# Routing on un-normalised rows in one core's attention and mixture-of-experts layer

## The chip, the cores and the metric

The kernel runs on one core of a Trainium2 chip. Its engines work side by side and wait for each other by semaphores: TensorE (PE in the profile) for matrix products, VectorE (DVE), ScalarE (ACT), GpSimd (POOL), and SyncE (SP), which here only issues transfers. Weights and activations move between DRAM and on-chip memory by 16 DMA engines. Products land in PSUM, eight banks of 512 f32 columns. The metric is the device time of one execution in microseconds; the time before is the median of three runs, 981.4 us (980.87 to 981.65).

## The reference

One trunk layer over 512 tokens of width 1024, all in float32:

```
h   = LN_in(x)
mix = two attentions of 8 heads each (forgetting, stick-breaking), up-projected,
      merged with sigmoid gates, then  merged @ w_out
h   = LN1(alpha*h + mix)                         # gain ln1_g, bias ln1_b
g   = h @ w_group + b_group ;  group = argmax(g) # 4 groups
e   = (h @ w_expert_router + b)[8 experts of that group]
the two largest e are the token's experts; gate = p_group * renormalised p_expert
ffn = sum over the two of gate * (silu(h @ w1[x]) * (h @ w3[x])) @ w2[x]
out = LN2(alpha*h + ffn)
```

There are 32 experts, each with w1 and w3 of 1024x512 and w2 of 512x1024. Tokens are sorted to experts, so which rows an expert gets is known only after the routing.

## The kernel before, in words

The program is one instruction stream per engine, written out by hand; the order of each stream and the semaphores are all that sets the order of the work. Tokens lie in four tiles of 128 rows (TT = 4), the width in eight slices of 128 (KT = 8).

*Mixer.* Eight rounds of attention (a pair of heads each, four query blocks `u`), then the up-projections, the merge, and the output projection. Where a product must be nearly exact it is split: a factor is cut into a high part in fp32r (ScalarE copies it) and a low part (VectorE or GpSimd subtracts), and three fp32r products are summed (`split_product`). In the last round ScalarE, VectorE and GpSimd also split the factors of what follows: `sticks_lo` makes ys_lo (L925), `wout_lo` makes some slices of wo_lo (L920), GpSimd makes wus_lo (L560) and three slices of wo_lo (L564).

*Output projection, LN1, routing.* `project_out(t)` is 2 x 24 products per tile (L1377 to L1379). VectorE adds the result to alpha*h (L1045), takes moments, normalises (L867), multiplies by ln1_g and adds ln1_b (L1051, L1052). Only then TensorE transposes the finished row tile (`turn_h1`, L1424) and multiplies it with the routing weights, padded to 128 columns (`route`, L1435). These are placed between the projections of later tiles; for the last two tiles they come behind the last projection. After all four tiles VectorE chooses group and experts for all of them at once (`first_max`, L1072 to L1076), TensorE counts each token's rank in its expert (L1456), VectorE turns ranks into slots (64 per expert, overflow blocks behind) and into one-hot matrices `oh` (L1140, L1143).

*Parts and gather.* ScalarE interleaves the finished rows (L772), GpSimd cuts them into three bf16 parts (L574 to L579). An expert's rows are gathered by products of these parts with the one-hot matrix (L1464): three parts x four tiles x eight slices for a group of four experts with 256 columns. The first group is gathered in pieces of 64, 64 and 128 columns, expert by expert. ScalarE and VectorE copy the result to `xg` (L792, L1172).

*Experts.* Groups of four, eight groups, and rarely more for overflow. Per expert: W1 and W3 products (L1495), silu and multiplication, two transposes (L1514), W2 product (L1526), and a store to DRAM by slot. The next group's gather is spread between them. SP loads W1 and W3 into two pairs of buffers and W2 into four; each refill (L433, L437) waits for the product that last read the buffer. Before the first refill eight matrices can be loaded ahead: two early, four after the last output projection, one after the last routing product, one after GpSimd's parts (its buffer holds the interleaved rows). In the last group before the change SP issues the W1 and W3 of the last two experts behind all W2.

*End.* GpSimd gathers each token's two rows from DRAM, TensorE sums them with the residual, LN2 follows, SP stores the output.

Of the kernel before, what the change touches and what calls it, by code (L numbers as in the profile page):

```python
# [26 lines left out]
ALU = mybir.AluOpType  # L27
# [39 lines left out]
PART_STEPS = 10  # L67
# [27 lines left out]
def build(nc, x, ln_in_g, ln_in_b, w_in, b_forget, w_up_fox, w_up_sb, w_out, ln1_g, ln1_b,  # L95
          w_group, b_group, w_expert_router, b_expert_router, w1, w3, w2, ln2_g, ln2_b, out):
    ctx = ExitStack()
    with ctx:
# [43 lines left out]
        parts = at("parts", b1 + 16 * KB, [P, 3, TT, D], BF16)  # L142
# [3 lines left out]
        wr = at("wr", b2 + 8 * KB, [P, KT, P])  # L146
# [11 lines left out]
        oh = at("oh", b3 + 16 * KB, [P, TT, QB * CAP], BF16)  # L158
        hp = [at(f"hp{t}", r[5] + 4 * KB * t, [P, KT, P]) for t in range(TT)]
        silu = at("silu", b3 + 18 * KB, [P, 2 * P])  # L160
        hm = at("hm", b3 + 19 * KB, [P, 2 * P])
        hmT = at("hmT", b3 + 20 * KB, [P, 2, P])
        ysb = at("ysb", b3 + 22 * KB, [P, 2, S])
        rt = [at(f"rt{n}", b3 + 26 * KB + 512 * n, [P, TT, E]) for n in range(8)]
        ovc = at("ovc", b3 + 30 * KB, [P, MAXOV, E])
        cnt8 = at("cnt8", b3 + 18 * KB, [P, E, 8])
        ehot = at("ehot", b3 + 19 * KB, [P, TT, E], BF16)
        b4 = b3 + 32 * KB
        rows = at("rows", b4, [P, 2, D])
        ys_hi = at("ys_hi", b4, [P, PAIRS, S], F32R)  # L170
# [42 lines left out]
        rest = sm("rest", [P, D // 4])  # L213
# [5 lines left out]
        ioi = at("ioi", cur - QB * CAP * 4, [P, QB * CAP], I32)  # L219
# [5 lines left out]
        ps = ctx.enter_context(nc.psum_tensor("ps", [P, 8, S], F32))  # L225
        fdram = nc.dram_tensor("forget_sums", (NH, S), F32, kind="Internal").ap()
# [81 lines left out]
        h1_ok = sem("h1_ok")  # L308
        h1t_mm = sem("h1t_mm")
# [3 lines left out]
        part_s = sem("part_s")  # L313
        wr_ok = sem("wr_ok")
        hp_ok = sem("hp_ok")
# [46 lines left out]
        def _(sp):  # L362
# [21 lines left out]
            sp.dma_start(rows[:, 1, :], ln_in_b.partition_broadcast(P)).then_inc(rows_in[0], 16)  # L384
            for c, done in ((Q, q_mm), (K, k_mm), (V, v_mm)):
                sp.wait_ge(done, 1)
                load_raw(c, P + c * DH)
# [54 lines left out]
            sp.dma_start(rows[:, 0, :], ln1_g[0].partition_broadcast(P)).then_inc(rows_in[1], 16)  # L442
            sp.dma_start(rows[:, 1, :], ln1_b[0].partition_broadcast(P)).then_inc(rows_in[1], 16)
            load_w13(0, 0, 0)
            sp.wait_ge(wr_ok, 1)
            sp.dma_start(wr[:, :, 0:NG], w_group[0].rearrange("(k p) c -> p k c", p=P)).then_inc(wr_in, 16)
            sp.dma_start(wr[:, :, NG:NR], w_expert_router[0].rearrange("(k p) c -> p k c", p=P)).then_inc(wr_in, 16)
            sp.wait_ge(o_mm, 2 * TT)
# [18 lines left out]
            with sp.Fori(0, MAIN - 1) as g:  # L467
# [16 lines left out]
            with sp.Else():  # L484
                sp.nop()
            for n in range(2):

                sp.wait_ge(y_out[n], groups * (QB * 48) + 16)
# [12 lines left out]
        def _(pool):  # L501
# [26 lines left out]
            pool.tensor_scalar(gw4[:], io[:, 0:4], float(QB), None, ALU.mult).then_inc(consts, 1)  # L528
            pool.dma_start(rbias[:, 0:NG], b_group[0].partition_broadcast(P)).then_inc(rb_in, 16)
# [36 lines left out]
            pool.wait_ge(up_mm, KT)  # L566
            pool.memset(wr[:], 0.0).then_inc(wr_ok, 1)

            pool.wait_ge(mg, KT)
            pst = Steps(pool, part_s)  # L570
            for t in range(TT):
                pool.wait_ge(hp_ok, t + 1)
                whole = hp[t][:].rearrange("p k q -> p (k q)")
                pst.done(pool.tensor_copy(parts[:, 0, t, :], whole))  # L574
                pst.done(pool.tensor_tensor(parts[:, 1, t, :], whole, parts[:, 0, t, :], ALU.subtract))
                for c in range(0, D, D // 4):
                    q = slice(c, c + D // 4)
                    pst.done(pool.tensor_tensor(rest[:], whole[:, q], parts[:, 0, t, q], ALU.subtract))
                    pst.done(pool.tensor_tensor(parts[:, 2, t, q], rest[:], parts[:, 1, t, q], ALU.subtract))  # L579

# [6 lines left out]
            for t in range(TT - 1):  # L587
                pool.wait_ge(fin_v, t + 1)
                pool.tensor_tensor(h[:, t, :], h[:, t, :], rows[:, 1, :], ALU.add).then_inc(fin_p, 1)
# [3 lines left out]
        def _(act):  # L593
# [80 lines left out]
            def attend(j, it, fox, last):  # L674
# [3 lines left out]
                for u in range(TT):  # L678
# [48 lines left out]
                    elif u == 2:  # L727
# [3 lines left out]
                        act.wait_ge(s_prob, 8 * PAIRS)  # L731
                        act.wait_ge(pt_mm, 8 * it + 6)
                        for k in WO_DVE:
                            act.activation(wo_hi[:, k, :], wout[:, k, :], ACT.Copy).then_inc(wo_h, 1)
# [17 lines left out]
            for k in WO_LATE:  # L752
                act.activation(wo_hi[:, k, :], wout[:, k, :], ACT.Copy).then_inc(wo_h, 1)
# [7 lines left out]
            def h1t_copy(t):  # L761
                if t > 0:
                    act.wait_ge(r_mm, t)
                for c in range(2):
                    act.wait_ge(h1t_mm, 2 * t + c + 1)
                    act.activation(h1T[:, 4 * c:4 * c + 4, :], ps[:, 4 + c, :].rearrange("p (k c) -> p k c", c=P),
                                   ACT.Copy).then_inc(h1t_a, 1)

            def interleave(t):

                act.wait_ge(h1_ok, t + 1)
                act.activation(hp[t][:].rearrange("p k q -> p q k"), h[:, t, :].rearrange("p (q k) -> p q k", k=KT),  # L772
                               ACT.Copy).then_inc(hp_ok, 1)

            for t in range(TT):
                rsqrt(TT + t, t)
                if t > 0:
                    h1t_copy(t - 1)
                    interleave(t - 1)
            h1t_copy(TT - 1)  # L780
            interleave(TT - 1)

# [4 lines left out]

            def xg_copy(done, n, cols, copied):

                act.wait_ge(done, n)  # L790
                for b in range(0, 4, 2):
                    act.activation(xg[:, 2 * b:2 * b + 2, cols],  # L792
                                   ps[:, b, :].rearrange("p (k c) -> p k c", k=2)[:, :, cols],
                                   ACT.Copy).then_inc(copied, 1)
# [790 lines left out]
```

## Time and profile before

| | |
|---|---|
| median of three runs | 981.4 us |
| profiled execution | 981.07 us |
| its span, first to last instruction | 979.5 us |
| busy: TensorE, VectorE, ScalarE, GpSimd | 886.5, 388.0, 217.0, 187.7 us |
| mean granted TensorE clock | 0.982 |
| bytes moved by DMA | 258.57 MB |

The sliced part of the page shows two halves. In the first 430 us TensorE is busy and DMA is not; from about 437 us DMA stands at nine tenths and more, but for one slice, until 930 us. Between the two there is a stretch in which VectorE is full and TensorE nearly idle, with a lower granted clock. A time in a row is counted from the start of the span. "x16" counts instructions; a line ends in what released the engine if it sat idle before. TensorE's matmuls are pipelined, so the spacing of their starts is their price, not the length of one.

### The profile page before, as it was taken

Reading aid. Unit: us, or ns where it says so; the run is one execution under the profiler, and the core shown is the slowest. Engines: PE = TensorE matmul, PEld = TensorE weight load, DVE = VectorE, ACT = ScalarE, POOL = GpSimd, SP = SyncE. Lnnn points to the kernel's source line nnn. Section 1 sums busy time; section 2 is a strip of 40 time slices with the busy share of each in tenths; the row PEclk is TensorE's granted clock in tenths of the full one; section 3 lists DMA queues with packets and bytes.
Section 4 is the critical chain, followed back from the end, with each engine's and each line's share of the span. In section 5 each row is a group of like instructions: output and inputs, shape, how many; then the busy total and the mean of one; then the engine's idle time right before and its main releaser. Section 6 shows DMA issues by size and latency. Waiting matters only on the chain.

```text
span 979.5 us, 14893 instructions
## 1 busy us (share of the span) xinstructions
PE 886.5 (91%) x5750; PEld 581.6 (59%) x5750; DVE 388.0 (40%) x797; ACT 217.0 (22%) x417; POOL 187.7 (19%) x129
## 2 busy tenths in 40 slices
PE   2799999999999989992899999999999999998884
PEld 2477777777777638882666655555555555553431
DVE  7537667666656597557312002020200202001017
ACT  2424344354243333122100001010100101001002
POOL 5414244234234250077000000000000000000023
PEclk9999999999999999997899999999999999999998
DMA  8063234632262520409799999999999999999924
GB/s 238 23 194 86 66 106 128 193 87 65 64 211 103 200 81 9 133 25 423 291 374 407 399 428 429 431 428 428 429 428 428 429 429 428 429 429 428 385 81 188
DMA packets 71570, 258.57 MB, mean 264 GB/s; under 512 B 9593, under 2 KB 50569, under 8 KB 59121
## 3 DMA queue, kind: packets, MB, share of 16 engines
q1 hardware_dynamic: 66224, 248.71, 64.5%
q10 hardware_dynamic: 4032, 5.18, 1.5%
q0 software_dynamic: 1280, 4.23, 1.2%
q8 instruction: 21, 0.34, 0.1%
q14 instruction: 13, 0.10, 0.0%
HBM read 250.82 MB, written 15.68 MB: 272 GB/s over the span
## 4 chain that ended last, share of the span: by engine, by line
PE 66%; DMA 23%; DVE 8%; ACT 1%; issue 1%; SPq 1%; POOL 0%; DVEq 0%; ACTq 0%; POOLq 0%
DMA ring<-in_w_dram 21%; PE ps L1495 15%; PE ps L1254 8%; PE ps L1255 7%; PE ps L1256 7%; PE ps L1526 6%; PE ps L1464 5%; PE ps L1283 2%; PE ps L1377 2%; PE ps L1378 2%; PE ps L1379 2%; PE ps L1292 2%; PE ps L1303 2%; PE ps L1320 2%; DVE ys_lo L925 1%
## 5 line engine op out<-in xcount | busy, mean ns | idle before, releaser
L1495 PE MATMUL ps<-ring,xg 128*64 128x256 f32 x2048 | 241.4, 389 | 18.3 <-DMA ring<-in_w_dram 17.6
L1495 PEld LDWEIGHTS ps<-ring,xg 128*64 128x64 f32 x2048 | 142.6, 134 | 124.5 <-DMA ring<-in_w_dram 35.3
L1181 DVE TENSOR_TENSOR hm<-silu,ps 128x256 f32<-128x256 f32 x32 | 13.5, 422 | 354.0 <-PE ps L1495 354.0
L1464 PE MATMUL ps<-oh,parts 128*128 128x256 bf16 (+2 forms) x960 | 95.9, 256 | 6.9 <-DVE oh L1143 6.9
L584 POOL DMA_INDIRECT yg<-y_by_slot,destu x8 | 7.7, 957 | 486.3 <-SPq L489 484.2
L1464 PEld LDWEIGHTS ps<-oh,parts 128*128 128x128 bf16 x960 | 77.3, 101 | 25.1 <-issue 18.4
L551 POOL TENSOR_TENSOR w_lo<-w_raw,w_hi 128x1024 fp32r<-128x1024 f32 x21 | 55.0, 2621 | 120.9 <-ACT w_hi L607 120.9
L815 ACT ACTIVATE ysb<-ps 128x512 f32<-128x512 f32 x32 | 19.1, 597 | 263.2 <-PE ps L1526 263.2
L1254 PE MATMUL ps<-hT_hi,w_lo 128*128 128x512 f32 x192 | 76.6, 399 | 0.0
L1256 PE MATMUL ps<-hT_hi,w_hi 128*128 128x512 f32 x192 | 74.9, 390 | 0.0
L1255 PE MATMUL ps<-hT_lo,w_hi 128*128 128x512 f32 x192 | 74.9, 390 | 0.0
L1526 PE MATMUL ps<-ring,hmT 128*64 128x512 f32 x256 | 58.5, 598 | 2.6 <-DVE hmT L1187 2.6
L1526 PE MATMUL ps<-w,hmT 128*64 128x512 f32 x256 | 58.5, 598 | 1.0 <-DVE hmT L1187 1.0
L1254 PE MATMUL ps<-hT_hi,g_lo 128*128 128x512 f32 x128 | 50.8, 397 | 0.0
L1255 PE MATMUL ps<-hT_lo,g_hi 128*128 128x512 f32 x128 | 49.9, 390 | 0.0
L1256 PE MATMUL ps<-hT_hi,g_hi 128*128 128x512 f32 x128 | 49.9, 389 | 0.0
L551 POOL TENSOR_TENSOR g_lo<-g_raw,g_hi 128x1024 fp32r<-128x1024 f32 x14 | 37.0, 2643 | 59.5 <-ACT g_hi L607 59.5
L988 DVE COPY probT<-ps 128x512 f32<-128x512 f32 (+3 forms) x32 | 15.7, 491 | 80.1 <-PE ps L1292 80.1
L1256 PEld LDWEIGHTS ps<-hT_hi,w_hi 128*128 128x128 f32 x192 | 36.0, 188 | 7.6
L1255 PEld LDWEIGHTS ps<-hT_lo,w_hi 128*128 128x128 f32 x192 | 36.1, 188 | 6.9
L1254 PEld LDWEIGHTS ps<-hT_hi,w_lo 128*128 128x128 f32 x192 | 36.1, 188 | 6.9
L975 DVE TENSOR_TENSOR_SCAN left<-left,zero 128x512 f32<-128x512 f32 (+3 forms) x32 | 39.5, 1276 | 0.0
(224 smaller groups left out, 1197.5 us busy)
## 6 DMA issues: line engine op xcount, KB each, us to landing
ring<-in_w_dram SPq DMA_DIRECT2D x80, 2048.0 KB, 21.9
w<-in_w_dram SPq DMA_DIRECT2D x16, 2048.0 KB, 22.9
w_raw<-in_w_in_dram SPq DMA_DIRECT2D x24, 512.0 KB, 3.9
g_raw<-in_w_in_dram SPq DMA_DIRECT2D x16, 512.0 KB, 3.9
wout<-in_w_out_dram SPq DMA_DIRECT2D x1, 4096.0 KB, 12.8
y_by_slot<-ysb ACTq DMA_DIRECT2D x64, 64.0 KB, 6.6
h<-in_x_dram SPq DMA_DIRECT2D x4, 512.0 KB, 5.3
negf<-forget_sums SPq DMA_DIRECT2D x8, 256.0 KB, 4.3
```

The costliest lines, as they stand in the source:

```text
L551: pool.tensor_tensor(low[c], raw[c], high[c].bitcast(F32), ALU.subtract).then_inc(lo_ok[c], 1)
L975: marks[a] = own.mark(dve.tensor_tensor_scan(rev, rev, zero[:, :].to_broadcast([P, W]), 1.0, ALU.mult, ALU.add))
L1254: pe.matmul(ps[0:width, bank, :], low[c][:, k, :], hT_hi[:, k, :], start=(m == 0), stop=False)
L1255: pe.matmul(ps[0:width, bank, :], high[c][:, k, :], hT_lo[:, k, :], start=False, stop=False)
L1256: mm = pe.matmul(ps[0:width, bank, :], high[c][:, k, :], hT_hi[:, k, :], start=False, stop=(m == KT - 1))
L1283: pe.matmul(ps[:, a, 0:W], qT[own, i * P:(i + 1) * P], kT[own, 0:W], start=True, stop=True).then_inc(score, 1)
L1292: mm = pe.transpose(ps[:, 2 + a, s * P:(s + 1) * P], prob[:, a, s * P:(s + 1) * P], ident[:])
L1303: mm = pe.matmul(ps[64 * a:64 * a + 64, 4, i * P:(i + 1) * P], vp[:, s, 64 * a:64 * a + 64], probT[:, a, s * P:(s + 1) * P], start=(s == 0 ...
L1320: mm = pe.matmul(ps[:, bank, :], wupf[:, e, k * P:(k + 1) * P], yT[:, e, :], start=(e == 0), stop=(e == PAIRS - 1))
L1464: mm = pe.matmul(ps[:, dk // 2, (dk % 2) * 256 + cols.start:(dk % 2) * 256 + cols.stop], parts[:, c, t, dk * P:(dk + 1) * P], oh[:, t, col ...
L1495: mm = pe.matmul(ps[64 * half:64 * half + 64, 4 + c, 0:256], xg[:, k, q * CAP:(q + 1) * CAP], cols[:, k, half], start=(k == 0), stop=(k == ...
L1526: mm = pe.matmul(ps[64 * half:64 * half + 64, 7, :], hmT[:, k % 2, 64 * (k // 2):64 * (k // 2) + 64], w[:, k * D + half * S:k * D + half * ...
```

## The change

Routing works on rows before LN1's scale and shift. With mean m and inverse deviation r of a row, LN1(row) @ W equals r * (row @ (g*W)) - r * m * colsum(g*W) + b @ W. VectorE scales the routing weights once (`wrb` by ln1_b, `wr` by ln1_g, 36 columns, no padding), TensorE makes the column sums with a matrix of ones (`column_sums`), and `logits` puts mean and deviation on behind the product. So `turn_h1` waits only for the sum with the projection, half a tile at a time, and stands inside the next projection; for the last tile half of it stands inside its own.

Experts are chosen tile by tile (`choose`), ranks are counted tile by tile, and the one-hot matrix of expert 0 comes from the rank in it alone (`first_slots`). The rows are normalised without gain and bias (`xhat`), cut into two fp32r parts, the high one by ScalarE (`rows_hi`), the low one by VectorE (`rows_lo`); GpSimd has no part in it. The gather for expert 0 is begun for three tiles before the last has chosen. LN1's gain and bias are put on the gathered rows as scale and bias of the copy to `xg` (`affine`), and on the rows themselves for the residual (`gain_bias`), for the last two tiles inside expert 0. The gates are computed later.

In the last attention round the three early `sticks_lo` move ahead of a probability copy, and all wo_lo slices of VectorE move behind the attention. SP loads the routing weights first, LN1's rows into a buffer of their own, six matrices ahead and then W2 of expert 2 and, inside expert 0, of expert 3; LN2's rows come behind the last weights, and in the last group each expert's W1, W3 and W2 are asked for in turn. Four small loads of ln1_g and ln1_b are added at the start.

```diff
-WO_POOL, WO_DVE, WO_LATE = (0, 1, 2), (4, 5), (3, 6, 7)
+WO_POOL, WO_DVE = (0, 1, 2), (3, 4, 5, 6, 7)
+FIRST_EARLY, FIRST_LATE = (0, 1, 2, 3, 4, 6), (5, 7)
-        parts = at("parts", b1 + 16 * KB, [P, 3, TT, D], BF16)
+        pa_hi = [at(f"pa_hi{t}", b1 + (16 + 4 * t) * KB, [P, D], F32R) for t in range(TT)]
-        w2buf = [ring[2], ring[5], at("w2_2", b1, [P, UNIT]), at("w2_3", b2 + 8 * KB, [P, UNIT])]
+        w2buf = [ring[2], at("w2_1", b1, [P, UNIT]), at("w2_2", b2 + 8 * KB, [P, UNIT]), ring[5]]
...
             load_w13(1, 1, 0)
+            load_w2(1, 1)
+            sp.wait_ge(r_mm, TT)
+            sp.wait_ge(ga0_mm, 1)
+            sp.wait_ge(dest_ok, 1)
             load_w2(2, 2)
-            sp.wait_ge(h1_ok, TT)
-            sp.dma_start(rows[:, 0, :], ln2_g[0].partition_broadcast(P)).then_inc(rows_in[2], 16)
-            sp.dma_start(rows[:, 1, :], ln2_b[0].partition_broadcast(P)).then_inc(rows_in[2], 16)
-            sp.wait_ge(r_mm, TT)
-            load_w2(3, 3)
-            sp.wait_ge(part_s, PART_STEPS * TT)
-            load_w2(1, 1)
+            for q in range(QB):
+                refill_w13(q, q + 2, q % 2)
+                sp.wait_ge(ye_mm, q + 1)
+                load_w2(q + QB, q)
+                if q == 0:
+                    sp.wait_ge(h1_ok, TT)
+                    load_w2(3, 3)
...
-            for q in range(QB - 2):
-                refill_w13(QB * (MAIN - 1) + q, QB * (MAIN - 1) + q + 2, q % 2)
+            for n in range(E - 2 * QB, E - 2):
+                refill_w13(n, n + 2, n % 2)
+                if n + 2 >= E - QB:
+                    sp.wait_ge(ye_mm, n + 3 - QB)
+                    load_w2(n + 2, (n + 2) % QB)
...
+                    if last and u == 2:
+                        for e in range(PAIRS - 1):
+                            sticks_lo(e)
                     dve.wait_ge(pt_mm, 8 * it + 2 * u + 2)
...
+            for t in range(TT):
+                seen = [add_out(t, 0)]
+                if t > 0:
+                    rows_lo(t - 1)
+                    if t > 1:
+                        first_slots(t - 2)
+                    chosen = choose(t - 1)
+                    if t < TT - 1:
+                        gain_bias(t - 1)
+                seen.append(add_out(t, 1))
+                variance(t, seen)
+                if t == TT - 1:
+                    first_slots(t - 1)
+                xhat(t)
+            chosen = choose(TT - 1)
+            rows_lo(TT - 1)
+            first_slots(TT - 1)
...
+            for t in range(TT):
+                project_out(t, 0, range(0, 4))
+                if t > 0:
+                    turn_h1(t - 1, 0)
+                    turn_h1(t - 1, 1)
+                    if t > 1:
+                        rank(t - 2)
+                project_out(t, 0, range(4, KT))
+                if t > 0:
+                    route(t - 1, 0)
+                    route(t - 1, 1)
+                project_out(t, 1, range(0, 4))
+                if t == TT - 1:
+                    turn_h1(t, 0)
+                project_out(t, 1, range(4, 6))
+                if t == TT - 1:
+                    route(t, 0)
+                project_out(t, 1, range(6, KT))
+                if t == 0:
+                    column_sums()
+            turn_h1(TT - 1, 1)
+            rank(TT - 2)
+            route(TT - 1, 1)
...
+            for t in range(TT - 1):
+                for dk in FIRST_EARLY:
+                    gather_first(t, dk)
...
-                for c in range(3):
+                for c, part in enumerate((pa_hi, pa_lo)):
                     mm = pe.matmul(ps[:, dk // 2, (dk % 2) * 256 + cols.start:(dk % 2) * 256 + cols.stop],
-                                   parts[:, c, t, dk * P:(dk + 1) * P], oh[:, t, cols],
-                                   start=(t == 0 and c == 0), stop=(t == TT - 1 and c == 2))
+                                   part[t][:, dk * P:(dk + 1) * P], oh[:, t, cols],
+                                   start=(t == 0 and c == 0), stop=(t == TT - 1 and c == 1))
```

## Rows read from the trace of the kernel before

**Rows 1.** Stretches: busy time (count) per engine, granted clock, DMA share, GB/s.

```profile
472.00:478.00 6.00, 5.30 (x53) 4.02 (x52) 0.73 (x4) 1.36 (x3) 0.00 (x0) 0.93 0.01 5
478.00:545.00 67.00, 65.51 (x636) 42.51 (x634) 11.34 (x32) 6.87 (x16) 0.00 (x0) 1.00 0.96 381
545.00:928.00 383.00, 362.03 (x2730) 204.05 (x2728) 47.40 (x120) 32.00 (x64) 0.00 (x0) 1.00 1.01 428
928.00:930.00 2.00, 2.00 (x16) 0.92 (x14) 0.00 (x0) 0.60 (x1) 0.00 (x0) 1.00 0.17 74
```

**Rows 2.** Timeline of SP's queue: start, length, engine, line, transfer, count.

```profile
437.62 0.34 SPq L433 DMA_DIRECT2D ring<-in_w_dram  x1
...
477.17 3.82 SPq L433 DMA_DIRECT2D ring<-in_w_dram  x2
...
505.83 0.33 SPq L437 DMA_DIRECT2D ring<-in_w_dram  x1
```

**Rows 3.** Chain of waits, before expert 0: start, length, engine, output, line.

```profile
467.16 5.29 PE ps L1464 x96
...
473.14 7.47 PE ps L1495 x64
```

**Rows 4.** Chain of waits, last experts.

```profile
920.08 3.87 PE ps L1495 x32
...
929.19 7.27 PE ps L1495 x64
...
938.06 3.68 PE ps L1526 x16
```

**Rows 5.** Timelines of VectorE, GpSimd and TensorE, end of the last attention.

```profile
352.44 8.36 DVE L925 TENSOR_TENSOR ys_lo<-yT,ys_hi 128x512 fp32r<-128x512 f32 x3
...
368.25 0.69 DVE L925 TENSOR_TENSOR ys_lo<-yT,ys_hi 128x512 fp32r<-128x512 f32 x1
...
352.38 7.87 POOL L564 TENSOR_TENSOR wo_lo<-wout,wo_hi 128x1024 fp32r<-128x1024 f32 x3 [4.40 <-ACT wo_hi L730]
...
366.49 0.44 PE L1303 MATMUL ps<-probT,vp 128*64 128x128 f32 x4 [3.44 <-DVE probT L988]
```

**Rows 6.** Stretch behind the idle time of group 5 (columns as in group 1).

```profile
366.50:370.50 4.00, 4.00 (x13) 3.06 (x14) 3.62 (x6) 3.50 (x5) 0.00 (x0) 0.57 0.31 131
```

**Rows 7.** Timeline of TensorE, output projection.

```profile
390.34 0.39 PE L1377 MATMUL ps<-wo_hi,mg_lo 128*128 128x512 f32 x1
...
412.10 1.03 PE L1424 MATMUL ps<-ident,h 128*128 128x128 f32 x8
...
423.87 1.95 PE L1435 MATMUL ps<-wr,h1T 128*128 128x128 f32 x16
...
437.43 1.95 PE L1435 MATMUL ps<-wr,h1T 128*128 128x128 f32 x16
```

**Rows 8.** TensorE's weight loads by form: count, busy us, mean ns, idle before.

```profile
L1495 PEld LDWEIGHTS ps<-ring,xg 128*64 128x64 f32 x2048 | 142.6, 134 | 124.5 <-DMA ring<-in_w_dram 35.3 <-issue 9.1 <-ACT xg L792 0.8
...
L1464 PEld LDWEIGHTS ps<-oh,parts 128*128 128x128 bf16 x960 | 77.3, 101 | 25.1 <-issue 18.4
...
L1379 PEld LDWEIGHTS ps<-wo_hi,mg_hi 128*128 128x128 f32 x64 | 12.0, 188 | 2.5
```

**Rows 9.** Timeline of TensorE, gathers of 64, 128 and 256 columns.

```profile
480.54 2.97 PE L1464 MATMUL ps<-oh,parts 128*128 128x64 bf16 x96
...
495.28 5.53 PE L1464 MATMUL ps<-oh,parts 128*128 128x128 bf16 x96
...
533.43 1.47 PE L1464 MATMUL ps<-oh,parts 128*128 128x256 bf16 x12
...
547.23 1.47 PE L1464 MATMUL ps<-oh,parts 128*128 128x256 bf16 x12
```

**Rows 10.** Timeline of VectorE, a wide and a small operation.

```profile
407.25 1.23 DVE L1052 TENSOR_TENSOR h<-h,rows 128x1024 f32<-128x1024 f32 x1
...
449.00 0.17 DVE L1072 TENSOR_REDUCE r<-lg 128x4 f32<-128x16 f32 x1
```

More of the change, by code:

```diff
@@ L565, in _ @@
                                    ALU.subtract).then_inc(wo_l, 1)
[L566 to L579, printed above, removed]
             pool.wait_ge(stored, 1)
@@ L1187, in expert_group @@
                     dve.tensor_copy(hmT[:].rearrange("p j c -> p (j c)"), ps[:, 6, 0:2 * P]).then_inc(ht_ok, 1)
+                    if q == 0 and first:
+                        for t in range(TT - 2, TT):
+                            gain_bias(t)
                     if q == 1 and first:
@@ L1192, in expert_group @@
                     one_hot(own, g + 2)
-                    assert own.n == (2 * (TT + 1) if first else TT + 1)
-            xg_copy(ga0_mm, 1, slice(0, CAP), xg0_v)
+                    assert first or own.n == TT + 1
             expert_group(0, True, False)
@@ L1399, in _, with project_out @@
                 mm.then_inc(up_mm, 1)
-            def project_out(t):
+            def project_out(t, c, ks):
                 rows_ = slice(t * P, (t + 1) * P)
-                for c in range(2):
-                    cols = slice(c * S, (c + 1) * S)
+                cols = slice(c * S, (c + 1) * S)
+                if 0 in ks:
                     if t < 2:
@@ L1458, in _ @@
-            for s in range(TT):
-                mm = pe.matmul(ps[:, 7, 0:E], ones[:], ehot[:, s, :], start=(s == 0), stop=(s == TT - 1))
-            mm.then_inc(rank_mm, 1)
+                for k in ks:
+                    if t == 0 and c == 0:
+                        if k == 0:
+                            pe.wait_ge(wo_l, KT)
+                        pe.wait_ge(mg, k + 1)
+                    mm = split_product(2 * (t % 2) + c, (mg_hi[:, k, rows_], mg_lo[:, k, rows_]),
+                                       (wo_hi[:, k, cols], wo_lo[:, k, cols]), k == 0, k == KT - 1)
@@ new lines, in project_out, with column_sums @@
+                if KT - 1 in ks:
+                    mm.then_inc(o_mm, 1)
+            def column_sums():
+                pe.wait_ge(consts, 10)
+                pe.wait_ge(wr_ok, 2)
+                for side, weights in enumerate((wrb, wr)):
+                    for k in range(KT):
+                        mm = pe.matmul(ps[:, 6, 64 * side:64 * side + NR], onesf[:], weights[:, k, :],
+                                       start=(k == 0), stop=(k == KT - 1))
+                mm.then_inc(prep_mm, 1)
@@ new lines, in turn_h1, with route @@
+            def turn_h1(t, c):
+                pe.wait_ge(o_rd, 2 * t + c + 1)
+                if t > 0:
+                    pe.wait_ge(h1t_a, 2 * t + c - 1)
+                for k in range(4):
+                    mm = pe.transpose(ps[:, 4 + c, k * P:(k + 1) * P], h[:, t, (4 * c + k) * P:(4 * c + k + 1) * P],
+                                      ident[:])
+                mm.then_inc(h1t_mm, 1)
+            def route(t, c):
+                if c == 0:
+                    pe.wait_ge(prep_ok, 2)
+                    if t >= 2:
+                        pe.wait_ge(lg_ok, t - 1)
+                        pe.wait_ge(oh0_ok, t - 1)
+                pe.wait_ge(h1t_a, 2 * t + c + 1)
+                for k in range(4 * c, 4 * c + 4):
+                    mm = pe.matmul(ps[:, 6 + t % 2, 0:NR], h1T[:, k, :], wr[:, k, :],
+                                   start=(k == 0), stop=(k == KT - 1))
+                if c == 1:
+                    mm.then_inc(r_mm, 1)
@@ new lines, in rank, with gather_first @@
+            def rank(t):
+                pe.wait_ge(eh_ok, t + 1)
+                for s in range(t + 1):
+                    mm = pe.matmul(ps[:, 6 + t % 2, P + t // 2 * E:P + t // 2 * E + E], (tri if s == t else ones)[:], ehot[:, s, :],
+                                   start=(s == 0), stop=(s == t))
+                mm.then_inc(rank_mm, 1)
+            def gather_first(t, dk):
+                pe.wait_ge(oh0_ok, t + 1)
+                pe.wait_ge(pa_l, t + 1)
+                for c, part in enumerate((pa_hi, pa_lo)):
+                    mm = pe.matmul(first_place(dk), part[t][:, dk * P:(dk + 1) * P], oh0[:, t, :],
+                                   start=(t == 0 and c == 0), stop=(t == TT - 1 and c == 1))
+                return mm
@@ new lines, in _ @@
+            turn_h1(TT - 1, 1)
+            rank(TT - 2)
+            route(TT - 1, 1)
+            pe.wait_ge(o_rd, 2 * TT)
+            pe.wait_ge(h1t_a, 2 * TT)
+            for t in range(TT - 1):
+                for dk in FIRST_EARLY:
+                    gather_first(t, dk)
+            pe.wait_ge(eh_ok, TT)
+            for s in range(TT):
+                pe.matmul(ps[:, 7, 64:64 + E], ones[:], ehot[:, s, :], start=(s == 0), stop=(s == TT - 1))
+            rank(TT - 1)
+            for dk in FIRST_EARLY:
+                gather_first(TT - 1, dk)
@@ L1531, in expert_group @@
                     if first and q == 1:
-                        pe.wait_ge(xg_a, 2)
-                        pe.wait_ge(xg_v, 2)
-            pe.wait_ge(part_s, PART_STEPS * TT)
-            pe.wait_ge(oh0_ok, TT)
-            for dk in range(KT):
-                mm = gather(dk, slice(0, CAP))
-            mm.then_inc(ga0_mm, 1)
+                        pe.wait_ge(xg_a, 4)
+                        pe.wait_ge(xg_v, 4)
             expert_group(0, True, False)
```

366 lines of the change are left out of this document (198 added, 168 removed).

## Prediction

> **What bounds the kernel now.** I read the sliced page first: DMA is a third to a half busy for 430 us and then stands at nine tenths up to 930 us. From there on the kernel is a stream of expert weights, and its end is the start of that stream, plus its bytes, plus its holes, plus what TensorE must still do once the last byte is there. The table of stretches gives the holes [rows 1]: 428 GB/s between 545 and 928 us, a share of 0.01 in the 6.0 us from 472 to 478 us, 0.96 in the 67 us behind it. So the holes are 5.9 us and about 2.7 us. At 428 GB/s one matrix of 2.1 MB takes 4.9 us and one expert, three matrices and its stores, about 15.0 us. TensorE's own period for an expert, between two equal gathers, is 13.8 us (547.23 - 533.43) [rows 9]: it is faster than the stream, if only by 1.2 us.
>
> The queue of SP says why the holes are there [rows 2]. Of the eight matrices that fit ahead, four wait for the last matmul of the output projection and two for what follows it; SP issues the first of them at 437.62 us (I call this point T0). The next refill needs expert 0's first product, at 477.17 us, long after those six have landed. The chain says what lies between T0 and expert 0 [rows 3]: LN1 of the last tile, routing in VectorE, the first gather at 467.16 us, expert 0 at 473.14 us, T0 + 35.5. The other small hole, before 505.83 us, is W2 of expert 5, waiting for expert 1 to end.
>
> The tail is the third thing [rows 4]. The stream ends by 928 to 930 us [rows 1], but expert 31's products start at 929.19 and its last at 938.06 for 3.68 us: 941.7, which is 13.7 us behind the last byte, because the last bytes are W1 and W3 of expert 31 and TensorE is still at expert 30 when they land.
>
> **The change part by part.** The sum is made against the profiled execution: 981.07 us, with a span of 979.5; the median of the runs is 0.3 us above it.
>
> *End of the last attention.* VectorE needs 8.36 us for three subtractions of ys_lo, of which one by itself takes 0.69 (the fourth, at 368.25), since GpSimd runs three subtractions of wo_lo in the same time [rows 5]. Then two of wo_lo stand in front of the last probability copy, and TensorE idles 3.44 us at 366.49. The change puts the three ys_lo ahead of GpSimd's work (3 x 0.61, done at 352.3) and both wo_lo behind the copy. What is late next: the four short masks of the last row now meet GpSimd. In rows 5 VectorE gets one such operation through per GpSimd operation, so three of the four are done when GpSimd stops at 360.25, and the rest (about 1.4 us) ends at 361.8 against 362.7. Values then start near 363.0 instead of 366.49: 3.5 us. Behind the idle time the granted clock was 0.57 for 4.0 us, close to the 1.2 GHz level [rows 6]; that cost 4.0 x 0.43 = 1.7 us and goes with the idle time. Together -5.2. Bounds: -1, if the masks wait as long as the ys_lo did; -6. The Trainium skill, "SBUF — State Buffer", SBUF: two separate sides, has it that a VectorE operation with two SBUF inputs and a GpSimd operation take the shared ports in turn, each for a whole instruction. By that rule moving ys_lo alone is no gain where the masks inherit the wait; the trace agrees that it is one in turn, and the masks are counted so above.
> GpSimd's ten operations per tile for the three bf16 parts go altogether; of the stream, only W2 of expert 1 waited for them.
>
> *The output projection.* Before, 390.34 to 437.43 is 47.1 us: 192 products at 0.2265 = 43.5, two transposed tiles at 0.8 to 0.9 and one routing product at 1.78 [rows 7]. After, three and a half transposed tiles (3.0), three and a half routing products and 16 column sums lie in front of T0. Routing drops from 128 to 36 columns. No row has 36: a lower bound is 36/128 of 0.111 us per record, an upper one is the same 0.111. I take the upper one, because the weight load of a 128-column f32 operand is what stays (next paragraph): 3.5 x 1.78 = 6.2 for routing, 32 records x 0.111 = 3.5 for the sums, 0.2 for two rank counts. 12.9 against 3.5: +9.4, with a low end of +5. VectorE must keep up: per tile two sums with PSUM and their statistics 2.7 (0.69 and 0.65 each), low part 1.2, as other operations over 128x1024 [rows 10], or twice that for its strided read, first slots 0.5, choice 18 small operations at 0.2 to 0.25 (0.17 and a gap [rows 10]) about 4, gain and bias 2 x 1.23 [rows 10], statistics and normalising 2.5: 13.4 us against 13.5 on TensorE. That is a tie, and the transpose waits for VectorE in it; 0 to +4 us, I take 0, as the waits of one tile are taken up by the shorter last one. T0 becomes 437.4 - 5.2 + 9.4 = 441.6.
>
> *From T0 to expert 0.* Last sum and statistics 2.0, the inverse root on two engines 1.3, normalising 0.8, choice 4.0, low part 1.2 (beside TensorE's count), first slots 0.5: 9.8 us. Then 28 gathers of 64 columns at 0.11 = 3.1 and eight scaled copies shared by two engines 0.9: expert 0 starts at T0 + 13.8 = 455.4 against 473.14 before. The 36 other early gathers lie in the 5 us in which VectorE chooses. If the clock has fallen by then, the 28 take 6.
>
> *Price of a gather.* Two parts instead of three: 64 instead of 96 per group. bf16 cost 30 ns at 64 columns, 57 at 128 and 110 to 120 at 256 [rows 9]. A row in fp32r exists for 512 columns alone, 227 ns. The weight load of a bf16 tile is 101 ns on its own row, of an f32 or fp32r tile with 128 columns 188, of an f32 tile with 64 columns 134 [rows 8]: 54 ns for 64 more columns, so 107 for 128, and that is the spacing that 128-column f32 transposes and routing show (0.8/8 and 1.78/16 [rows 7]). Lower bound of a gather: 107 ns at 64, 128 and 256 columns alike; upper bound: the f32 price, 222 ns at 128 (two records) and about 440 at 256. I take 0.11, as 512 columns at 227 is one pass. So expert 0's gather goes from 2.9 to 7.0 us, expert 1's from 5.5 to 7.0, and an expert of later groups from 24 x 0.11 = 2.6 to 1.8: 13.0 us per expert.
> The Trainium skill, "TensorE: Matmul & The Clock Gate", Weight-path perf modes — Fast Weight Load (FWL) and DoubleRow, says that only operands that are not FP32 have the fast weight load, and LDWEIGHTS there is columns / 1.2 ns. By that rule two 4-byte parts with 64 columns cost more than three bf16 parts did; the rows agree, 188 against 101.
>
> *The stream.* Four matrices follow T0 (19.6 us, to T0 + 21), W2 of expert 2 follows the first gather (issued near 457.5, lands at 467.7), W13 of expert 2 is asked for at 459.5. Nothing is left of the hole of 5.9. From expert 0's start the queue holds 12.2 us and six matrices (29.4): 41.6 us, and expert 1 ends after 20 + 20 = 40. The 2.7 of the small holes shrink; I leave 1.0 of them. The LN2 rows, 1 MB, leave the stream for its end: -2.4. GpSimd's ports and the four small LN1 loads fall into the idle DMA time from 25 to 44 us: nothing. End of the stream: 928.0 + 4.2 - 5.9 - 1.7 - 2.4 = 922.2.
>
> *Tail.* SP's last group now asks for W1, W3, W2 of each expert in turn, so that the last matrix is W2 of expert 31. With bytes at X + 4.9 each from expert 25 on and 13.0 us (12.6 without gather) on TensorE, experts 26 to 30 end at X + 24, 37, 50, 63, 75, expert 31's products at X + 83, its W2 lands at X + 83.3, and the last product ends at X + 88.2: 4.9 behind the last byte instead of 13.7, so -8.8. Bounds: 4.2 (W2 alone) and 13.7.
>
> Sum: the last product at 922.2 + 4.9 = 927.1 instead of 941.7, -14.6; the stores, the gather from DRAM and LN2 behind it stay. 981.1 - 14.6 = 966.5.
>
> **Rivals.**
> 1. *Short fp32r gathers cost the f32 price.* For: no row of 64 or 128 columns. Expert 1's gather is 14.2 us, expert 0's perhaps too; expert 1 ends 7 to 14 us later against a cover of 1.6, and the first gather takes 3 more. +5 to +9: about 973.
> 2. *Slower: 256 columns cost the f32 price as well.* 16 x 0.44 = 7.0 us per expert instead of 2.6: 18.2 us on TensorE against 15.0 of the stream, so TensorE sets the end. Experts 0 to 3 at 20, 27, 26, 26, 24 at 18.2, four at 12.6: 455.4 + 99 + 437 + 50 + 37.8 + 1.6 = 1081. It decides from 0.24 us per gather on. Against: 227 ns at 512.
> 3. *VectorE sets T0.* Low part at 2.3, choice at 5.5, the masks' wait unchanged: T0 + 4 to + 8, and the stream moves with it: about 973. For: the tie above.
> 4. *Order of the last loads pays nothing* (TensorE lags by an expert when the stream ends): 966.5 + 8 = 974.5. Against: 2 us per expert are caught up over 24 experts.
> 5. *Better:* routing and sums at the low bound, no lag: 961.
>
> **How the numbers follow.** Forecast 0.50 (own range 963 to 970); rival 1 0.15, rival 2 0.06, rival 3 0.12, rival 4 0.05, rival 5 0.09; not at all as it says, within 0.2% of before or slightly slower, 0.03. The range 957 to 976 holds all but rival 2, the last case and the outer ends of the others. The runs of before lie within 0.1%, so 0.2%, 2 us, can be told from no change. Faster 0.91, same 0.02, slower 0.07.
>
> **What would show it.** Right: the output projection's last product at 440 to 443 us; expert 0's first at 453 to 458; no slice under 0.9 DMA share behind T0; gathers spaced by 0.11 us; the last load W2, and the last product 4 to 6 us behind it. Wrong: gathers at 0.2 us or more, TensorE never waiting for a load, holes behind expert 1, transposes that wait for VectorE by more than 2 us per tile.

## The result and the profile after

The changed kernel takes 975.33 us (median of 4 runs, 974.65 to 976.05) against 981.13 (980.26 to 981.65) for the kernel before on the same chip: a ratio of 0.9942, with a 95% interval of 0.9925 to 0.9959. That is 5.8 us less, where 14.6 less were forecast. The profiled execution takes 976.05, with a span of 974.3.

**End of the last attention**, against [rows 5, 6]. Timelines of VectorE, GpSimd and TensorE, and one stretch of TensorE's table (busy time and count per engine, granted clock, DMA share, GB/s):

```profile
350.11 1.88 DVE L950 TENSOR_TENSOR ys_lo<-yT,ys_hi 128x512 fp32r<-128x512 f32 x3
...
352.19 7.07 POOL L600 TENSOR_TENSOR wo_lo<-wout,wo_hi 128x1024 fp32r<-128x1024 f32 x3 [4.39 <-ACT wo_hi L751]
...
356.98 2.43 DVE L994 TENSOR_TENSOR left<-left,upto 128x128 f32<-128x128 f32 x1
359.33 0.28 DVE L996 TENSOR_TENSOR beta<-beta,keep 128x128 f32<-128x128 f32 x1
...
362.41 0.44 PE L1404 MATMUL ps<-probT,vp 128*64 128x128 f32 x4 [0.47 <-DVE probT L1013]
...
362.40:366.40 4.00, 3.99 (x20) 3.20 (x21) 3.61 (x6) 3.48 (x5) 0.00 (x0) 1.00 0.90 356
```

ys_lo has gone ahead of GpSimd's work. Of the last masks, the first shown still waits its turn (2.43 us) and the next, behind GpSimd's last operation, is free (0.28). TensorE's idle time is 0.47 us instead of 3.44, and the clock behind it is 1.00.

**Output projection**, against [rows 7, 10]. Timelines of TensorE and, last, VectorE:

```profile
384.69 0.39 PE L1478 MATMUL ps<-wo_hi,mg_lo 128*128 128x512 f32 x1
...
395.58 1.87 PE L1526 MATMUL ps<-wrb,onesf 128*128 128x36 f32 x16
397.28 2.26 PE L1526 MATMUL ps<-wr,onesf 128*128 128x36 f32 x16
...
400.77 0.63 PE L1478 MATMUL ps<-wo_hi,mg_lo 128*128 128x512 f32 x1
401.20 0.63 PE L1479 MATMUL ps<-wo_lo,mg_hi 128*128 128x512 f32 x1
...
432.93 0.66 PE L1535 MATMUL ps<-ident,h 128*128 128x128 f32 x4 [1.06 <-DVE h L1067]
...
436.31 1.87 PE L1547 MATMUL ps<-wr,h1T 128*128 128x36 f32 x16
...
438.33 2.22 DVE L1088 TENSOR_TENSOR pa_lo<-h,pa_hi 128x1024 fp32r<-128x1024 f32 x1 [0.41 <-ACT pa_hi L789]
```

It starts 5.65 us earlier, and then takes 60.5 us up to SP's first issue behind it (445.18) instead of 47.3. Right behind the column sums the products start 0.43 us apart instead of 0.23, and a transpose waits 1.06 us for VectorE.

**From there to expert 1**, against [rows 3]: the chain of waits (start, length, what).

```profile
453.11 2.05 DVE pa_lo L1088
...
455.57 6.20 PE ps L1564 x28
461.85 1.30 ACT xg L809 x4
463.20 9.26 PE ps L1640 x64
472.45 9.37 PE ps L1609 x64
...
483.33 5.72 PE ps L1671 x16
```

The clock in the same time, from the table of stretches, and gathers of 64 columns before and after it falls, then of 128 and 256 ([rows 9]):

```profile
446.00:449.50 3.50, 2.82 (x27) 2.71 (x27) 3.00 (x12) 1.14 (x4) 0.00 (x0) 1.00 0.95 318
449.50:463.00 13.50, 11.47 (x63) 11.22 (x62) 8.42 (x33) 3.33 (x7) 0.00 (x0) 0.52 1.01 430
...
472.00:476.50 4.50, 4.50 (x42) 4.12 (x37) 0.42 (x1) 0.00 (x0) 0.00 (x0) 1.00 1.03 441
476.50:487.00 10.50, 9.49 (x41) 6.64 (x42) 5.08 (x9) 1.29 (x4) 0.00 (x0) 0.54 0.44 187
...
448.24 0.28 PE L1564 MATMUL ps<-oh,pa_hi 128*128 128x64 f32 x1
448.35 0.28 PE L1564 MATMUL ps<-oh,pa_lo 128*128 128x64 f32 x1
...
455.81 0.40 PE L1564 MATMUL ps<-oh,pa_lo 128*128 128x64 f32 x1
456.02 0.40 PE L1564 MATMUL ps<-oh,pa_hi 128*128 128x64 f32 x1
...
496.51 0.28 PE L1609 MATMUL ps<-oh,pa_hi 128*128 128x128 f32 x1
496.62 0.28 PE L1609 MATMUL ps<-oh,pa_lo 128*128 128x128 f32 x1
...
559.95 0.28 PE L1609 MATMUL ps<-oh,pa_hi 128*128 128x256 f32 x1
560.06 0.28 PE L1609 MATMUL ps<-oh,pa_lo 128*128 128x256 f32 x1
```

At the full clock the gathers start 0.11 to 0.12 us apart at 64, 128 and 256 columns, as forecast. But twice, during 64-column gathers, the clock goes to 0.50 (1.2 GHz), and they are then 0.21 apart. It stays there for much of what follows: expert 0's first products (9.26 instead of 7.47 at the full clock) and its W2 products (5.72 instead of 3.65).

**The stream**, against [rows 1, 2]: SP's timeline and stretches of 1 us (the DMA share is the last number but one).

```profile
445.18 0.33 SPq L459 DMA_DIRECT2D ring<-in_w_dram  x1
...
489.09 0.80 SPq L463 DMA_DIRECT2D ring<-in_w_dram  x2
...
481.00:482.00 1.00, 1.00 (x6) 0.94 (x6) 0.15 (x1) 0.15 (x1) 0.00 (x0) 0.50 0.24 98
...
489.00:490.00 1.00, 1.00 (x12) 0.57 (x10) 0.00 (x0) 0.60 (x1) 0.00 (x0) 1.00 0.00 0
490.00:491.00 1.00, 1.00 (x12) 0.63 (x10) 0.00 (x0) 0.00 (x0) 0.00 (x0) 1.00 1.34 262
```

Expert 0 ends at 489.05. SP's next two loads wait for that end, and the stream has run dry at 481.3: it stands still until 490.0, for 8.7 us, where before it was 5.9.

**The tail**, against [rows 4]: the chain, and the last bytes.

```profile
904.60 23.09 DMA ring<-in_w_dram
...
927.73 3.87 PE ps L1640 x32
...
933.20 3.68 PE ps L1671 x16
...
930.00:934.00 4.00, 2.89 (x20) 1.36 (x18) 1.70 (x8) 0.00 (x0) 0.00 (x0) 1.00 0.68 281
```

TensorE now waits for the last matrices. The last product ends at 936.9, some 4 us behind the last bytes instead of 13.7, and 9.8 later than forecast.

### The profile page after: what moved, and what is told of

Read it like the earlier page. It is cut to its first block, busy times and chain, and to the rows that moved or that the text cites. A ratio compares the mean times of both kernels' runs of the same rounds, so it can differ in the third digit from the quotient of the medians.

```text
span 974.3 us, 14385 instructions
## 1 busy us (share of the span) xinstructions
PE 896.2 (92%) x5462; PEld 592.2 (61%) x5462; DVE 403.2 (41%) x872; ACT 226.2 (23%) x437; POOL 148.5 (15%) x89
## 4 chain that ended last, share of the span: by engine, by line
PE 64%; DMA 25%; DVE 7%; issue 1%; ACT 1%; SPq 1%; POOL 0%; DVEq 0%; ACTq 0%
DMA ring<-in_w_dram 24%; PE ps L1640 14%; PE ps L1355 8%; PE ps L1356 8%; PE ps L1357 8%; PE ps L1671 5%; PE ps L1609 4%; PE ps L1421 3%; PE ps L1384 2%; PE ps L1393 2%; PE ps L1404 2%; PE ps L1478 2%; PE ps L1480 2%; PE ps L1479 2%; DMA yg<-y_by_slot,destu 1%
## 5 line engine op out<-in xcount | busy, mean ns | idle before, releaser
L1609 PE MATMUL ps<-oh,pa_hi 128*128 128x256 f32 (+2 forms) x288 | 76.6, 301 | 0.0
L1609 PE MATMUL ps<-oh,pa_lo 128*128 128x256 f32 (+2 forms) x288 | 71.8, 285 | 0.0
L1609 PEld LDWEIGHTS ps<-oh,pa_hi 128*128 128x128 f32 x288 | 56.2, 195 | 11.3 <-issue 11.3
L1671 PE MATMUL ps<-ring,hmT 128*64 128x512 f32 x256 | 60.5, 616 | 2.1 <-DVE hmT L1287 2.1
L1609 PEld LDWEIGHTS ps<-oh,pa_lo 128*128 128x128 f32 x288 | 56.2, 195 | 0.0
```

The lines of the kernel that those rows point to most:

```text
L1609: mm = pe.matmul(ps[:, dk // 2, (dk % 2) * 256 + cols.start:(dk % 2) * 256 + cols.stop], part[t][:, dk * P:(dk + 1) * P], oh[:, t, cols], ...
L1671: mm = pe.matmul(ps[64 * half:64 * half + 64, 7, :], hmT[:, k % 2, 64 * (k // 2):64 * (k // 2) + 64], w[:, k * D + half * S:k * D + half * ...
```

## The experiments

The theory: 64-column fp32r gathers go along with a granted clock of half the rate; this makes expert 0 longer, its end comes after the stream has run dry, and the standstill eats what the tail gives. (The 64-column gathers of bf16 parts in the kernel before, 2.97 us for 96, stood at a clock of 1.00 [rows 1, 9], so the columns alone are not it.) The first rival puts the fall down to TensorE's idle times ahead of the gathers (0.78 us at 445.15, and 0.68 ahead of 447.33). The second holds that the standstill is no loss by itself. All edits are to the changed kernel; ratios are to the kernel before.

**Wider gather in expert 0 (c_wide).**

```diff
-                            mm = gather(dk, FIRST_COLS[q])
+                            mm = gather(dk, slice(CAP, QB * CAP) if q == 0 else FIRST_COLS[q])
```

> The first gather inside expert 0 takes 192 columns instead of 64 (the extra 128 are gathered again in expert 1): the same 64 products and the same 64 weight loads, three times the columns. Theory (the 64-column products let the granted clock fall, and the half clock then prices gather and W2): the clock stays at 1.00 through expert 0, the gather takes 64 x 0.114 = 7.3 us instead of 9.37, the W2 products 3.65 instead of 5.72, expert 0 ends 4.1 us earlier, near 485, and the kernel takes 971.2. Rival (the clock falls for another reason, as idle time before): gather 9.4 or longer, no gain, 975 to 978.

Measured: 971.54 us, 0.9889 [0.9873, 0.9906]. Stretch of the wide gather, and the W2 products behind it:

```profile
471.00:483.50 12.50, 11.26 (x86) 8.73 (x86) 5.36 (x10) 1.29 (x4) 0.00 (x0) 1.00 0.70 298
...
479.98 3.65 PE L1671 MATMUL ps<-ring,hmT 128*64 128x512 f32 x16 [1.24 <-DVE hmT L1287]
```

With three times the columns at the same number of products, the clock holds and W2 takes 3.65 us. Nothing ahead of the gather was changed, so for this fall the first rival is out. The other profiled executions agree: in all seven with the 64-column form inside expert 0 the gather takes 8.3 to 9.7 us, in all six with the 192-column form 7.34.

**Wider gathers ahead of expert 0 (d_dup).**

```diff
-                    mm = pe.matmul(first_place(dk), part[t][:, dk * P:(dk + 1) * P], oh0[:, t, :],
+                    mm = pe.matmul(ps[:, bank, col:col + 4 * CAP].rearrange("p (r c) -> p r c", c=CAP),
+                                   part[t][:, dk * P:(dk + 1) * P],
+                                   oh0[:, t, :].unsqueeze(1).to_broadcast([P, 4, CAP]),
```

> The gathers ahead of expert 0 read the same 64 one-hot columns four times over, 256 columns per product, with products, weight loads and all idle times ahead of them unchanged. Theory (narrow products): no fall of the granted clock at 450 us, the last 28 take 28 x 0.119 = 3.3 us instead of 6.2, expert 0's products 7.3 instead of 9.26, expert 0 ends 4.9 us earlier: 970.4. Rival (the idle times of TensorE between 445 and 448 us let the clock fall): 0.21 us per gather as now or more, 975 to 980.

Measured: 971.65, 0.9897 [0.9880, 0.9913]. Two stretches and expert 0's products:

```profile
447.00:453.00 6.00, 6.00 (x29) 6.00 (x29) 5.40 (x21) 2.09 (x1) 0.00 (x0) 0.50 1.01 431
453.50:473.00 19.50, 17.52 (x156) 14.18 (x155) 11.57 (x49) 3.27 (x8) 0.00 (x0) 1.00 1.01 430
...
460.50 7.47 PE L1643 MATMUL ps<-ring,xg 128*64 128x256 f32 x64 [1.44 <-ACT xg L809]
```

The expectation "no fall at 450 us" missed: the clock fell as early as 446.7, ahead of the wide gathers (from 447.54), so something that stands before them (idle times, transposes, 36-column routing) goes with a fall here; in the profiled execution of m_dup (below), with the same instructions up to there, it doesn't fall. Within the wide gathers it came back at 453.4, and the last 28 and expert 0's first products ran at the full clock. Expert 0's own 64-column gather, unchanged here, brings it to 0.50 again from 474. This execution took 968.0 us, the other three 971.6 to 972.9; what differs in those isn't seen.

**Idle times filled (a_fill).**

```diff
+            def filler():
+                for k in range(3):
+                    pe.matmul(ps[:, 0, :], pa_hi[0][:, k * P:(k + 1) * P], pa_hi[0][:, 0:S], start=True, stop=True)
+            filler()
             turn_h1(TT - 1, 1)
             rank(TT - 2)
+            filler()
             route(TT - 1, 1)
```

> The changed kernel with six extra fp32r products of 512 columns (0.227 us each) in TensorE's two idle times behind the output projection (0.78 us ahead of the last transposes, 0.68 ahead of the last routing); their results are not used. Theory (narrow products hold the clock down whatever stands before them): the clock falls within a few us of the 64-column gathers all the same, 975. Rival (the idle times bring it down, and the narrow gathers would not): the clock stays at 1.00 up to expert 0, the last 28 gathers take 3.1 us, expert 0's products 7.3, 970.4.

Measured: 974.78, 0.9939 [0.9923, 0.9955]. The stretches on both sides of the fall:

```profile
444.00:451.00 7.00, 6.90 (x57) 6.06 (x55) 5.97 (x23) 3.00 (x4) 0.00 (x0) 1.00 0.85 314
451.50:464.50 13.00, 8.99 (x48) 7.78 (x50) 8.25 (x32) 1.60 (x6) 0.00 (x0) 0.50 1.00 429
```

With TensorE busy for 6.90 of 7.00 us the clock falls all the same, 4 us into the 64-column gathers. Filling the idle times doesn't save it, so the first rival is out for the first fall as well, as far as one profile shows. The Trainium skill, "TensorE: Matmul & The Clock Gate", What's actually happening, says that the gate goes by how busy the engine has been of late; busy time as the profile counts it doesn't tell the two levels apart here.

**The standstill filled (e_order).** Gain and bias of tiles 2 and 3 move ahead of the copies of expert 0's gather on VectorE, and on SP:

```diff
-                sp.wait_ge(ye_mm, q + 1)
-                load_w2(q + QB, q)
                 if q == 0:
                     sp.wait_ge(h1_ok, TT)
                     load_w2(3, 3)
+                sp.wait_ge(ye_mm, q + 1)
+                load_w2(q + QB, q)
```

> VectorE puts gain and bias of the last two tiles ahead of its wait for expert 0's gather (done near 478 us instead of 488), and SP asks for W2 of expert 3 ahead of its wait for expert 0's end. TensorE's instructions and expert 0's end (489) are unchanged. Theory (the end of the kernel is the stream's end, and the 9 us in which the stream stands still from 481 to 490 us are lost in it): one matrix of 4.9 us falls into the hole, 970.4. Rival (behind expert 0 TensorE is what is late, and the stream only follows): no change, 975.3.

Measured: 974.68, 0.9925 [0.9897, 0.9954]: the rival's value, and an interval that holds the changed kernel's 0.9942 and, if barely, not the theory's 970.4. SP's timeline and two stretches:

```profile
476.56 11.59 SPq L463 DMA_DIRECT2D ring<-in_w_dram  x2
...
509.17 0.33 SPq L463 DMA_DIRECT2D w<-in_w_dram  x1
...
480.00:490.00 10.00, 8.99 (x42) 3.77 (x44) 1.43 (x5) 1.89 (x5) 0.00 (x0) 0.68 0.64 241
505.00:510.00 5.00, 5.00 (x26) 1.94 (x24) 1.86 (x6) 0.60 (x1) 0.00 (x0) 0.81 0.02 7
```

The share at 480 to 490 us rises from 0.13 to 0.64, and at 505 to 510, where it was 1.00, it is 0.02. W2 of expert 5 still waits for expert 1's end, at 509.17: the hole has only moved. A load issued earlier gains nothing here; what holds the stream is when experts 0 and 1 end on TensorE.

**One gather for experts 1 to 3 (a_merge).** FIRST_COLS is slice(CAP, QB * CAP), and expert 1 has neither gather nor copies:

```diff
-                    if first and q < 2:
-                        if q == 0:
-                            pe.wait_ge(oh_ok, TT)
+                    if first and q == 0:
+                        pe.wait_ge(oh_ok, TT)
                         for dk in range(KT):
-                            mm = gather(dk, FIRST_COLS[q])
+                            mm = gather(dk, FIRST_COLS)
```

> One gather of 192 columns inside expert 0 for experts 1 to 3, and none inside expert 1: as the run with 192 columns, and expert 1 is 64 products shorter as well (12.6 us instead of 20). Theory A (what is lost is the time in which the stream stands still, from the last landed matrix to SP's next issue at expert 0's end): expert 0 ends near 485, the stream stands still 4 us instead of 9, expert 1's end is early enough in either case: 970.5, 1 us below the run with 192 columns. Theory B (TensorE is late through expert 1, and the stream follows it): expert 1 ends at 498 instead of 509, 964.

Measured: 967.24, 0.9858 [0.9842, 0.9875], between the two. One stretch of it, and the same of c_wide:

```profile
505.00:510.00 5.00, 5.00 (x37) 3.81 (x37) 0.42 (x1) 0.00 (x0) 0.00 (x0) 1.00 1.03 442
```

```profile
505.00:510.00 5.00, 5.00 (x46) 3.04 (x44) 0.00 (x0) 0.98 (x2) 0.00 (x0) 1.00 0.84 298
```

Theory A left out the small standstills behind expert 1, which go too: from 505 to 545 us the stream moves 428 GB/s here and 395 in c_wide, worth some 3 us (an estimate from these two rates). Theory B asks too much, since from expert 1's end on the stream binds.

**The tail's order taken back (t_tail).** SP's loops of the last groups as before:

```diff
-            with sp.Fori(1, MAIN - 2) as g:
+            with sp.Fori(1, MAIN - 1) as g:
...
-            for n in range(E - 2 * QB, E - 2):
-                refill_w13(n, n + 2, n % 2)
-                if n + 2 >= E - QB:
-                    sp.wait_ge(ye_mm, n + 3 - QB)
-                    load_w2(n + 2, (n + 2) % QB)
+            for q in range(QB - 2):
+                refill_w13(QB * (MAIN - 1) + q, QB * (MAIN - 1) + q + 2, q % 2)
```

> The changed kernel with the old order of the last loads (all four W2 of the last group ahead of W1 and W3 of experts 30 and 31). Theory (the order pays as worked out): the last product ends 13 us behind the last byte instead of 4, +8.8: 984. Rival (order pays nothing because TensorE lags by an expert when the stream ends): 975.3.

Measured: 983.16, 1.0013 [1.0003, 1.0022]. The order is worth 7.8 us by the medians and 7.0 by the ratios, of the 8.8 forecast, and without it the change is no gain: all its other parts together lose about 1.3 us by the ratio.

**Column sums, and gain and bias (s_sums, s_sums5, m_dup, m_sums, m_gain, m_all).** m_dup is a_merge with d_dup, so no 64-column gather is left. s_sums and s_sums5 (the same kernel, in more runs) are the changed kernel with the sums alone; m_sums and m_gain add the sums, or gain and bias, to m_dup, and m_all adds both. The sums take wr and wrb, laid out as one tensor wr2, as one operand; gain_bias(0) and gain_bias(1) go from VectorE's loop over the tiles to its wait for expert 0's gather:

```diff
-                for side, weights in enumerate((wrb, wr)):
-                    for k in range(KT):
-                        mm = pe.matmul(ps[:, 6, 64 * side:64 * side + NR], onesf[:], weights[:, k, :],
+                for k in range(KT):
+                    mm = pe.matmul(ps[:, 6, 0:P].rearrange("p (s n) -> p s n", s=2)[:, :, 0:NR], onesf[:],
+                                   wr2[:, :, k * NR:(k + 1) * NR], start=(k == 0), stop=(k == KT - 1))
...
-                    if t < TT - 1:
-                        gain_bias(t - 1)
```

> The two sets of column sums as one moving operand of 72 columns: 8 f32 products (16 records) of 0.111 us instead of 16 (32 records), nothing else changed. Theory (TensorE's own work and its clock set the end of the output projection): 1.9 us instead of 3.8, and if the clock then does not fall behind them another 1.6 us: the first load behind the output projection is issued 1.9 to 3.5 us earlier, 971.8 to 973.4. Rival (VectorE's 13 to 15 us per tile set it): the transposes wait longer instead, 975.3.

> The 72-column sums alone in the changed kernel once more, with more rounds. If TensorE's sums are on the path: 973.5. If VectorE takes up what they save: 975.

> The merged gather of 192 columns together with the 256-column form of the gathers ahead of expert 0: no 64-column gather is left. Theory A (stream standing still between the last landed matrix at 481.4 and expert 0's end): expert 0 starts near 460.5 and ends near 480, the standstill is 0.5 us, 966. Theory B (TensorE late through expert 1): expert 1 ends near 492.5, 16 us earlier; by it the time falls until the stream binds, at about 960 to 964. If the clock falls all the same for the idle times before: about 970.

> The merged gather and the 256-column early gathers, with the 72-column sums alone. Theory (sums are work of TensorE ahead of the last matmul of the output projection): 16 records fewer at 0.111, and no fall of the clock behind them: 961.7 to 963.2. Rival (VectorE's work per tile is the limit and eats what TensorE saves): 965.

> The merged gather and the 256-column early gathers, with gain and bias of tiles 0 and 1 moved on VectorE behind expert 0's products, and the column sums as in the changed kernel. Theory (gain and bias hold up a transpose of the output projection): the waits of 1.06 and 0.19 us go, 963.8. Rival (they carry most of the 4.5 us between the two last runs): 961.

> The run before, with the 72-column sums, and with gain and bias of tiles 0 and 1 moved on VectorE from between two sums of the output projection to the wait for expert 0's gather. Theory (each term is its own): the first load behind the output projection 3 to 4.5 us earlier than in the changed kernel and nothing lost behind it: 962 to 963. Rival (the stream is not earlier, or a wait for h1 takes the place): 966.

| run | median us | ratio to before |
|---|---|---|
| s_sums | 975.03 | 0.9934 [0.9917, 0.9950] |
| s_sums5 | 973.03 | 0.9920 [0.9905, 0.9935] |
| m_dup | 965.03 | 0.9831 [0.9815, 0.9848] |
| m_sums | 962.98 | 0.9814 [0.9801, 0.9827] |
| m_gain | 962.62 | 0.9807 [0.9793, 0.9820] |
| m_all | 960.50 | 0.9785 [0.9768, 0.9801] |

The runs were not all made together, so the ratios are compared, at 981 us for 1. The first run of the sums shows 0.8 us against the changed kernel's 0.9942, within its interval; the second 2.2, and m_sums 1.7 against m_dup. Each of these intervals overlaps the one that it is compared with; together they put the sums on the path. Gain and bias give 2.4, more than the 1.06 us of wait that a transpose showed. Both together give 4.5 in m_all, clear of the intervals and about their sum. m_dup lies between its two theories, m_all 1.5 us below its own. SP's timeline and stretches of m_all:

```profile
440.05 0.33 SPq L460 DMA_DIRECT2D ring<-in_w_dram  x1
...
446.50:490.00 43.50, 38.10 (x302) 26.40 (x303) 29.33 (x80) 6.56 (x15) 0.00 (x0) 1.00 0.98 410
...
475.00:482.00 7.00, 7.00 (x62) 4.10 (x60) 2.04 (x2) 0.98 (x2) 0.00 (x0) 1.00 0.87 315
482.00:540.00 58.00, 56.89 (x427) 34.67 (x424) 11.30 (x31) 5.85 (x12) 0.00 (x0) 1.00 1.01 427
```

The stream starts 5 us earlier and has no hole but one of about a microsecond. At 960.5 us this kernel beats both.

The clock falls with wide gathers too, but for a shorter time. With 64 columns the last 28 early gathers take 6.2 us in all eight profiled executions that have them. With 256 they take 3.6 in four of five, and 5.12 in that of m_gain, where the clock falls within them, behind a wait of 2.04 us; m_dup has the same wait and no fall there. In m_all the clock is at 0.50 from 443.2 to 446.6, where the early gathers begin, and in m_dup, m_sums and m_gain for some 3 us behind expert 0's gather, so that W2 takes 5.3 us there. These falls last 3 to 7 us, those with the early 64-column gathers 14 to 20. What starts the short ones, and why the narrow gathers keep the clock down for so long, no run separates.

## Why the prediction was off

The sign held, the size did not. Step by step, in the prediction's order:

- *End of the last attention, -5.2*: 384.69 against 390.34 is -5.65. Right, by the steps given.
- *Output projection, +9.4*: measured +13.2. Routing at 1.70 us and sums at 3.8 were priced about right. Three things were not: the clock behind the sums (0.50 for 3.3 us, some 1.5 us; in other profiled executions, that of c_wide among them, it isn't there), the low part (2.22 us, taken as 1.2), and gain and bias standing ahead of a sum that TensorE waits for (2.4 by m_gain). VectorE took 15.0 us per tile (417.20 to 432.19, first sum to first sum) against the 13.4 added up. So the tie with VectorE, taken as 0, was a loss; rival 3 was right in kind. What the low part alone is worth no run shows. On the low part the Trainium skill, "SBUF — State Buffer", Door 1: The DMA port swizzle, says that each access that goes to a new 16-byte line pays a penalty; this operand strides by 32 bytes, and 2.22 us against 1.23 for a contiguous one of the same shape agrees.
- *From there to expert 0, 13.8*: measured 18.0. Of the 4.2 us too many, 3.1 are in the 28 gathers, 6.2 us instead of 3.1; most of the rest is the low part, 2.05 instead of 1.2. The prediction had this as an aside ("If the clock has fallen by then, the 28 take 6") and gave it no place in the sum or the rivals.
- *Price of a gather*: 0.11 at 64, 128 and 256 columns, and 13.2 us per expert against 13.0 forecast. Right at the full clock; rivals 1 and 2 are out. The spacing of 0.21 that the prediction named as a sign of being wrong did appear, but with the clock at half and not as an f32 price.
- *Stream: "Nothing is left of the hole of 5.9"*: this is the step that failed. Expert 0 took 25.85 us, not 20. Against rows at the full clock its first products lost 1.8 (9.26 for 7.47), its gather 2.1 (9.37 for expert 1's 7.31) and W2 2.1. It began 7.8 us later than forecast and ended 13.7 later. The cover of 41.6 us had been held against expert 1's end, but SP waits for expert 0's end first. Ahead of that wait stand only the 12.2 us and two of the six matrices, 22.0 us by the prediction's own figures: a cover of 2 us for the 20 of expert 0. The 4.2 us lost up to its start and the 5.9 within it, less these 2, make 8.1 (an estimate) of the 8.7 us measured; so by the same estimate the first of these losses alone would have opened a hole. c_wide, d_dup and a_merge show that the narrow gathers' clock costs these microseconds, e_order that asking earlier for one load doesn't win them back. m_dup, without such gathers and with expert 1's merged into expert 0's, takes 965.0 us, below the forecast, though its T0 is still late, at 444.4.
- *Tail, -8.8*: 7.0 to 7.8 by t_tail; right, if a little large.

The miss of 9.8 us at the last product is 3.6 from a T0 at 445.2 instead of 441.6 and 8.7 from the standstill, less some 2.5 in the tail, the small holes (1.0 was left for them) and the rest of the stream, which no run splits.

## What to carry to other kernels

A product whose time is its weight load can have two prices: look for the granted clock under it, and price whatever follows it at both levels, above all work that others wait for. A hole in a stream of weights belongs to the compute step that frees the buffers: follow the release, not the issue, since a load moved forward into the hole only moved the hole here. Hold the loads that are in hand against the first wait in the queue's order, not against a later one. Look at the order of the very last loads: here it was worth 7 to 8 us, the whole net gain of the change.

## What was not expected of the hardware

TensorE can be busy for 6.00 of 6.00 us by the profile at a granted clock of 0.50 (d_dup, 447 to 453 us): a full row of busy time is no sign of the full clock. A product that reads its columns four times over costs almost nothing at the full clock (0.12 us at 256 columns, 0.11 at 64), and here it brought some 4 us (d_dup). The fall behind the 36-column sums came in three of nine profiled executions of the same instructions (the changed kernel, t_tail and m_gain), so a difference of a microsecond or two between two single profiles around it says little.
